# Expert rows of two tables gathered in turn, one and one, in place of sixteen and sixteen

## What was changed

The list `fetches` is put together in another order. Before: 16 u rows of group q, 16 v rows of group q, then the next group; only for the last two groups both u blocks come first. After: the 16 u rows of group 0; then, for each further group q, u and v alternate, one u row of group q and one v row of group q-1; at the end the 16 v rows of group 15. Slots are assigned by place in the list as before, and what each engine computes, and in which order, stays.

```diff
-        GATHER_ORDER = [(q, part) for q in range(GROUPS - 2) for part in "uv"] + [
-            (q, part) for part in "uv" for q in range(GROUPS - 2, GROUPS)]
-        fetches = [(q, part, s) for q, part in GATHER_ORDER for s in range(TOPK)]
+        fetches = [(0, "u", s) for s in range(TOPK)]
+        for q in range(1, GROUPS):
+            for s in range(TOPK):
+                fetches += [(q, "u", s), (q - 1, "v", s)]
+        fetches += [(GROUPS - 1, "v", s) for s in range(TOPK)]
         fetch_no = {x: g for g, x in enumerate(fetches)}
```

## The computation

```python
def block(t):                                   # 128 tokens
    ...
    top_s, pos = lax.top_k(cand_s, PEER_TOPK)   # 8 heads, 16 of 256 candidates
    idx = jnp.take_along_axis(cand_i, pos, axis=-1)
    g = jax.nn.softmax(top_s, axis=-1)
    act = jax.nn.gelu(jnp.einsum('thkd,td->thk', expert_u[idx], t).astype(jnp.float32))
    return jnp.einsum('thk,thkd->td', (g * act).astype(t.dtype), expert_v[idx])
```

## The kernel as it stood

| what | value |
|---|---|
| median of 3 runs | 1841.99 us (1837.43 to 1875.59) |
| profiled execution | 1844.45 us, span 1842.3 us |
| busy: TensorE, VectorE, ScalarE, GpSimd | 82%, 62%, 34%, 34% |
| gather queue | 268.47 MB in 73728 packets |
| first and last gather issued | 444.80 and 1131.8 us |
| u gathers into arena, x152 | mean 1063 ns, idle before 250.7 us (201.7 of it ahead of the first) |
| v gathers into arena, x144 | mean 999 ns, idle before 43.9 us |
| gather, issue to landing | 4.6 to 9.2 us, median 6.6 us |

### Profiler output for the unedited kernel

How to read it: one execution, slowest core, us unless ns; L and a number is a source line. 1 busy time by engine, 2 the same in 40 slices (tenths; PEclk the granted TensorE clock), 3 DMA queues, 4 the chain that set the end, 5 groups by cost and what they waited for, 6 DMA issues and landing times. The chain is left out here.

```text
span 1842.3 us, 18041 instructions
## 1 busy us (share of the span) xinstructions
PE 1512.1 (82%) x6403; PEld 1004.8 (55%) x6403; DVE 1144.8 (62%) x2061; ACT 620.5 (34%) x978; POOL 619.8 (34%) x606
## 2 busy tenths in 40 slices
PE   6899989986997876678677739586999978769997
PEld 4445466655743332233333314473998766669985
DVE  4334337749566677677776777695774457647743
ACT  1788243221222121222224321102543335434432
POOL 0100000002777777777777774151000007100000
PEclk9899998798998898888888869798999978789998
DMA  9212334325999999999999997304555532135551
GB/s 338 80 46 92 102 111 154 138 72 193 394 384 388 394 406 409 408 406 409 349 409 408 405 366 284 137 1 137 194 184 184 163 120 101 60 103 171 186 192 46
DMA packets 156000, 420.22 MB, mean 228 GB/s; under 512 B 19100, under 2 KB 19964, under 8 KB 155912
## 3 DMA queue, kind: packets, MB, share of 16 engines
q0 software_dynamic: 73728, 268.47, 37.2%
q1 hardware_dynamic: 78208, 142.69, 22.9%
q10 hardware_dynamic: 3976, 7.91, 1.3%
HBM read 417.98 MB, written 1.05 MB: 227 GB/s over the span
## 5 line engine op out<-in xcount | busy, mean ns | idle before, releaser
L751 PE MATMUL bank<-arena 128*128 128x512 f32 (+7 forms) x1768 | 458.6, 428 | 106.8 <-ACT arena L1738 69.1
L751 PEld LDWEIGHTS bank<-arena 128*128 128x128 f32 (+2 forms) x1768 | 278.7, 209 | 285.6 <-issue 186.4
L751 PE MATMUL bank<-ring,arena 128*128 128x512 f32 x736 | 337.2, 618 | 100.8 <-ACT arena L1738 65.3
L751 PEld LDWEIGHTS bank<-ring,arena 128*128 128x128 f32 x736 | 145.0, 199 | 287.3 <-issue 214.8
L2081 DVE TENSOR_TENSOR w_split<-ring,w_split 128x2048 fp32r<-128x2048 f32 (+1 forms) x75 | 168.8, 2251 | 180.7 <-ACT w_split L1904 180.0
L693 POOL DMA_INDIRECT arena<-in_peer_u,arena x152 | 161.6, 1063 | 250.7 <-DVE arena L2528 201.7
L2538 DVE SCALAR_TENSOR_TENSOR arena<-arena 128x1024 f32<-128x1024 f32 x152 | 184.3, 1226 | 88.2 <-DMA arena<-in_peer_u,arena 83.7
L2081 DVE TENSOR_TENSOR arena<-arena 128x512 f32<-128x512 f32 (+8 forms) x240 | 183.4, 773 | 78.1 <-ACT arena L1559 39.8
L1904 ACT ACTIVATE w_split<-ring 128x2048 fp32r<-128x2048 f32 (+1 forms) x78 | 146.5, 1879 | 189.9 <-PE bank L751 185.2
L751 PE MATMUL bank<-x_high,w_split 128*128 128x256 f32 x1024 | 186.4, 285 | 3.7 <-DVE x_low L2081 3.7
L751 PE MATMUL bank<-arena,ring 128*128 128x256 f32 (+2 forms) x672 | 176.8, 421 | 10.4 <-issue 7.3
(11 more groups left out here) (272 smaller groups left out, 1372.7 us busy)
## 6 DMA issues: line engine op xcount, KB each, us to landing
ring<-in_mlp_w SPq DMA_DIRECT2D x64, 1024.0 KB, 5.3
ring<-in_w_ada SPq DMA_DIRECT2D x24, 1024.0 KB, 7.4
ring<-in_w_in SPq DMA_DIRECT2D x16, 1024.0 KB, 7.6
ring<-in_peer_w_query SPq DMA_DIRECT2D x8, 1024.0 KB, 7.3
ring<-in_att_w_in SPq DMA_DIRECT2D x8, 1024.0 KB, 5.2
ring<-in_w_out SPq DMA_DIRECT2D x4, 1024.0 KB, 6.4
arena<-in_norm_g ACTq DMA_DIRECT2D x8, 512.0 KB, 4.4
ring<-in_att_w_out SPq DMA_DIRECT2D x4, 1024.0 KB, 5.1
```

The lines of the kernel that those rows point to most:

```text
L751: return nc.tensor.matmul(o, lhsT, rhs, start=first, stop=last)
```

## A guess before measuring

The prediction took the row transfers to bound the kernel where the change acts. It summed 1842 - 8 (first groups) + 30 (piles) + 12 (slots) + 3 (end) to about 1879 and forecast 1878 us, range 1840 to 1908.

## Timing with the edit

Run time went up by 4.5%.

The changed kernel took 1925.05 us (median of 4 runs, 1917.29 to 1952.87) against 1857.03 us of the kernel before in the same comparison: 1.045 times as long (95% interval 1.037 to 1.053).

The account below looks back on a forecast made before the run.

Parts of the forecast that it names:

- The gathers bound the stage: From 445 to 1132 us row transfers bound the kernel: 512 gathers of 512 KB, 409 GB/s in a steady stretch.
- Piles of dots slow the issues, 25 to 45 us: In 13 groups about eight dots run back to back and lengthen issues: 25 to 45 us, entered as 30.
- Lone dots cost nothing: Dots outside piles, beside GpSimd's issues: the sum had no term for them, so no loss was counted.
- The first groups gain 8 us: In the first groups, where slots wait for TensorE's rows and 383 GB/s flow, the new order wins 8 us.
- Twelve us for slots at group 9: At group 9 VectorE waits for ScalarE's angles behind diagonals whose rows come at half the rate; slots run out, 12 us.
- Three us at the end: At the end VectorE's tables (36 us) start only after the last first-table row has come: some 3 us lost.

## Afterwards

### Why the prediction was wrong

The direction and the main mechanism were right; the term for longer issues was too small. It counted piles of dots alone, at 30 us, and left the lone dots out; together they cost 61 us more than before. It said 1878 us (1840 to 1908), and the changed kernel took 1.045 times the kernel before, 1917 us in the profile.

**The main cause, outright.** GpSimd's issue of a gather that begins while VectorE runs a dot with two operands waits for that dot's end: up to 1.99 us instead of 0.94. In the new order many more issues meet a dot that way, and the 512 issues take 59.5 us longer (527.1 to 586.6 us). With each dot replaced by a one-operand instruction of the same length (the product with the token left out) the new order took 1846.8 us in one run, against 1917 us with the dots; with the old order kept and only its dots bunched by a later start, the kernel became as slow as the changed one, 1924.9 us. The second part of the loss is slots freed too late by VectorE: GpSimd waited 18.0 us longer for them, of which 4.6 us came back as shorter waits for TensorE. With one-operand sums in both orders the gathers still took 17.5 us longer in the new one (683.7 against 666.2).

1. *The gathers bound the stage.* Right: the longer issues (59.5 us) and GpSimd's added idle time (13.3 us) add up to 72.8 us, all of the difference of the spans.
2. *Piles of dots slow the issues, 25 to 45 us.* The sum took 30 us, which was too little. Issues that met dots in a pile (back to back, within 1.2 us of a neighbour) lost 59.7 us, against 16.2 before: 43.5 us more, at the upper edge of the stated range. A pile was larger than the eight dots assumed where VectorE also waited 12.79 us for ScalarE (1.62 us in most groups). ScalarE's gelu stood there behind a copy of the last query block, the product for the search of the last heads' experts, which TensorE makes only after the second-table rows of an earlier group; ScalarE waited 27.29 us for it. Ten dots ran in that pile.
3. *Lone dots cost nothing.* This was the step that failed outright; the prediction counted only piles and had no term for the others. Issues that met a dot outside a pile lost 39.0 us, against 21.1 before, 17.9 us more. Before, dots came 1.28 us apart, paced by the gathers (182 of 255 starts lay 1.2 to 1.4 us after the last), and the issues, one in 1.24 us, fell into step with them: of 214 issues that began inside such a dot, 185 did so in its last 0.3 us, where the wait is short, and only 24 were lengthened by over 0.2 us. After, dots outside piles came 2.4 us and more apart and the step was lost: of 128 such issues 56 began in the last 0.3 us, and 67 were lengthened.
4. *The first groups gain 8 us.* About half of it came, and it was lost again. The waits for TensorE's rows went: before, twelve issues between 491 and 522 us waited 5.6 us beyond the usual 0.30 us, after the change one did, 0.9 us. But from 526 to 655 us the rate fell from 392 to 361 GB/s, as the longer issues and the first wait for a slot came in.
5. *Twelve us for slots at group 9.* Right in kind, too small, and only one of three places. Waits for a slot grew by 18.0 us. At group 9 VectorE waited 10.85 us for ScalarE's angles (7.05 before), and GpSimd 9.93 us for a slot; two more waits, 3.45 and 5.55 us at 587 and 686 us, followed VectorE's waits of 9.48 and 12.79 us for a gelu behind the two copies of the last query block, which the prediction had not looked at.
6. *Three us at the end.* The stretch from the last issue to the experts' sum went from 22.8 to 21.8 us; nothing was lost there.

The wait for the angles, from VectorE's timeline, then ScalarE's timeline, at the query block and ahead of the angles, all after the change:

```profile
928.24 0.39 DVE L2083 TENSOR_TENSOR small<-small 128x16 f32<-128x16 f32 x2 [10.85 <-ACT small L1813]
```

```profile
668.20 0.60 ACT L1702 ACTIVATE arena<-bank 128x512 f32<-128x512 f32 x1 [27.29 <-PE bank L753]
...
920.65 0.40 ACT L1740 ACTIVATE arena<-ident,arena 128x128 f32<-128x128 f32 x1 [2.15 <-PE bank L753]
923.21 0.40 ACT L1740 ACTIVATE arena<-ident,arena 128x128 f32<-128x128 f32 x1 [2.16 <-PE bank L753]
925.77 0.40 ACT L1740 ACTIVATE arena<-ident,arena 128x128 f32<-128x128 f32 x1 [2.16 <-PE bank L753]
```

ScalarE's diagonals (the matrices of weights for TensorE) follow the second-table rows at 2.56 us each, and everything queued behind them in its program comes later.

### What to carry to other kernels

Where GpSimd issues gathers at nearly the rate at which the DMA carries them out (here one in 1.24 us, against 1.28 us for 512 KB at 409 GB/s), look at what VectorE runs at the same moment: a two-operand instruction on SBUF cost transfer time here, and a one-operand one of the same length didn't. Work that VectorE does beside gathers is best kept in step with them or in a place where no gather is due; bunched up later it cost as much here (1924.9 us) as the change of order. And before two streams are interleaved, follow each in-order engine: what stands behind the stream that is now half as fast comes later too.

### What the runs showed of the hardware

- All 41 issues before and 126 after that began inside a dot and took over 1.14 us ended 0.80 to 0.83 us after that dot; the median issue takes 0.94 us. With one-operand instructions of the same length, 120 of them back to back, no issue that began inside one took over 1.14 us.
- Away from the dots, 16 issues before, 14 after and 3 with the one-operand form took over 1.14 us. All but the first gather of each kernel began inside another two-operand instruction of VectorE, mostly a tensor_tensor of 128x512, and ended 0.80 to 0.82 us after it. So the hold goes with two operands, whether the instruction is the dot or another.
- The Trainium skill, SBUF — State Buffer, section "Who interferes with whom", says that a VectorE instruction with two SBUF inputs contends with a GpSimd instruction that reads SBUF, and one with at most one input, outside the two-port modes, does not. The traces agree: up to 1.99 us beside the dots, 0.94 us beside the one-operand forms. The gather reads its row numbers from SBUF (the second name in `in_peer_u,arena`); that this read is what waits was not tried by itself.
- The order in which the two tables are read made no difference to the DMA: with one-operand sums, rows in turn went at 409 GB/s from 956 to 1085 us, and so did rows in blocks of sixteen.
- TensorE's granted clock does not explain the loss: from 655 to 870 us it was 0.97 of full speed after the change and 0.86 before, higher in the slower kernel.
